# Norm scales applied in the weight splits, and the FoX query pieces split into halves

### Which function is being tuned?

```python
def rmsnorm(x, g):
    y = x * lax.rsqrt(jnp.mean(x * x, axis=-1, keepdims=True) + EPS)
    return y * g

h = rmsnorm(x, g_mix[layer])
proj = h @ w_in[layer]
qa, ka, va, qf, kf, vf, fl, qm, gl = jnp.split(proj, SPLIT_POINTS, axis=-1)
# A: sliding-window attention with sinks and T5 bias; B: FoX; C: attention into 256 memory tokens
ya = swa_attention(rms(qa), rms(ka), va, sink_swa, rel_bias) @ w_o_swa
yf = forgetting_attention(rms(qf), rms(kf), vf, log_sigmoid(fl + b_forget)) @ w_o_fox
mk, mv = jnp.split(rmsnorm(mem, g_mem) @ w_mem_kv, 2, axis=-1)
ym = memory_attention(rms(qm), rms(mk), mv) @ w_o_mem
gates = sigmoid(gl + b_gate).reshape(B, S, 3, D_MODEL)
x = x + (gates[:, :, 0] * ya + gates[:, :, 1] * yf + gates[:, :, 2] * ym) @ w_out
u = square(relu(rmsnorm(x, g_mlp) @ w_mlp_up))
x = x + u @ w_mlp_down
```

### What was edited?

The scaling steps on GpSimd and VectorE go away. Each split of a weight piece that meets scaled tokens now carries the scale, once for each group of 128 features that the piece spans: one part for kv and gate, two for qf, memk and memv, four for swakv. qf is no longer in WHOLE: its four pieces are split in the last key block and multiplied as `three`. qa and qm stay whole, and x_whole gets its scale by a second operation on GpSimd, for which the queries wait (WHOLE_STEPS is 2). Steps beside the queries move by about one piece.

```diff
-WHOLE = [n for n, piece in enumerate(PIECES) if piece[0] in ("qf", "qa", "qm")]
+WHOLE = [n for n, piece in enumerate(PIECES) if piece[0] in ("qa", "qm")]
@@ AFTER
-    ("qf", 3): [("raw", J_QF), ("turn", "job", 7), ("ssq", J_QF)],
-    ("qa", 0): [("decay_mm",), ("lay_keys", 0), ("lay_keys", 1), ("exp_table",)],
-    ("qa", 1): [("decay_rows",), ("gate_bias",)],
-    ("qa", 2): [("dup", J_QF), SPLIT],
-    ("qa", 3): [],
-    ("qm", 0): [("raw", J_QA), SPLIT, ("turn", "job", J_QF)],
+    ("qf", 3): [("raw", J_QF)],
+    ("qa", 0): [("turn", "job", 7), ("ssq", J_QF)],
+    ("qa", 1): [("decay_mm",), ("lay_keys", 0), ("lay_keys", 1), ("exp_table",)],
+    ("qa", 2): [("decay_rows",), ("gate_bias",)],
+    ("qa", 3): [("dup", J_QF), SPLIT],
+    ("qm", 0): [("raw", J_QA), SPLIT],
     ("qm", 1): [SPLIT],
-    ("qm", 2): [("decay_second",), SPLIT],
+    ("qm", 2): [("turn", "job", J_QF), ("decay_second",), SPLIT],
...
-    ("gate", 1, 4): [SPLIT, ("prev_gain",)],
+    ("gate", 1, 4): [SPLIT],
...
-    ("gate", 2, 2): [SPLIT, ("x_prev",), ("mem_gain", 0)],
-    ("gate", 2, 3): [("gather", 7), ("out", 7), ("dup", J_QM), SPLIT, ("mem_gain", 1)],
+    ("gate", 2, 2): [SPLIT, ("x_prev",)],
+    ("gate", 2, 3): [("gather", 7), ("out", 7), ("dup", J_QM), SPLIT],
@@ make_timeline, last key block
-            beside = {0: [("turn", "job", 5), ("ssq", 6)], 1: [("x_whole",)], 3: [("dup", 6)], 5: [("aug_heads",)],
-                      6: [("turn", "job", 6)], 7: [SPLIT] * len(WHOLE) + [("kvout", 7), ("ssq", 7)]}
+            beside = {0: [("turn", "job", 5), ("ssq", 6)], 1: [("x_whole",)], 3: [("dup", 6), SPLIT], 4: [SPLIT], 5: [("aug_heads",), SPLIT],
+                      6: [("turn", "job", 6), SPLIT], 7: [SPLIT] * len(WHOLE) + [("kvout", 7), ("ssq", 7)]}
@@ block_program
-        WHOLE_STEPS = 1
+        WHOLE_STEPS = 2
+        def scaled_parts(n, first=0):
+            kind, *a = PIECES[n]
+            at, parts = {"kv": (G_MIX + a[0], 1), "qf": (G_MIX + 2 * a[-1], 2), "gate": (G_MIX + a[-1], 1), "swakv": (G_MIX + 4 * a[0], 4), "memk": (G_MEM + 2 * a[0], 2),
+                         "memv": (G_MEM + 2 * a[0], 2), "up": (G_MLP + a[-1], 1)}.get(kind, (None, 1))
+            wide = width(n) // parts
+            return [(slice(i * wide if i else first, (i + 1) * wide), None if at is None else vecs[:, at + i:at + i + 1]) for i in range(parts)]
@@ tensor, use
-                            landed = w(n, slice(kk * BANK, (kk + 1) * BANK))[2]
-                            last = mm(bank, x_whole[:, k], landed, start=k == 0, stop=k == KD - 1)
+                            if n in WHOLE:
+                                landed = w(n, slice(kk * BANK, (kk + 1) * BANK))[2]
+                                last = mm(bank, x_whole[:, k], landed, start=k == 0, stop=k == KD - 1)
+                            else:
+                                last = three(bank, *own(k), *weights(n, kk * BANK, BANK), k == 0, k == KD - 1)
@@ gpsimd
                         gp.tensor_tensor(x_whole, xt_own.hi.bitcast(F32), xt_own.lo.bitcast(F32), ALU.add).then_inc(x_whole_done, 1)
+                        pool.wait_ge(x_whole_done, 1)
+                        gp.tensor_tensor(x_whole, x_whole, gain(G_MIX, KD, P), ALU.mult).then_inc(x_whole_done, 1)
-                    elif what == "x" and tuple(a) in POOL_GAINS:
-                        ...
-                        gp.tensor_tensor(xt(j).landed[:, ks], xt(j).landed[:, ks], gain(G_MIX + ks.start, 2, P), ALU.mult
-                                         ).then_inc(x_gained_pool, 1)
-                    elif what == "prev_gain":
-                        pool.wait_ge(prev_landed, 16)
-                        gp.tensor_tensor(xt_prev.landed, xt_prev.landed, gain(G_MIX, KD, P), ALU.mult).then_inc(c_gained, 1)
-                    elif what == "mem_gain":
-                        ...
-                        gp.tensor_tensor(mem_t.landed[:, ks], mem_t.landed[:, ks], gain(G_MEM + 4 * half, 4, M), ALU.mult).then_inc(c_gained, 1)
@@ scalar, split
-                            copy(hi, landed).then_inc(w_first_hi, 1)
+                            copy(hi, landed, scale=vecs[:, G_MIX:G_MIX + 1]).then_inc(w_first_hi, 1)
...
-                        if PIECES[n][0] == "up":
-                            copy(hi, landed, scale=up_gain(n)).then_inc(w_hi_done, 1)
-                        else:
-                            copy(hi, landed).then_inc(w_hi_done, 1)
+                        for cut, scale in scaled_parts(n, 0 if n else W_FIRST.stop):
+                            hi, _, landed = w(n, cut)
+                            last = copy(hi, landed, **({} if scale is None else {"scale": scale}))
+                        last.then_inc(w_hi_done, 1)
@@ vector, x and split
-                        if tuple(a) not in POOL_GAINS:
-                            tt(part_of[2], part_of[2], gain(G_MIX, ks.stop, P), ALU.mult).then_inc(x_gained, 1)
...
-                            tt(lo, landed, hi.bitcast(F32), ALU.subtract).then_inc(w_first_lo, 1)
+                            lo_of(lo, landed, vecs[:, G_MIX:G_MIX + 1], hi).then_inc(w_first_lo, 1)
...
-                        lo_of(lo, landed, up_gain(n) if PIECES[n][0] == "up" else None, hi).then_inc(w_lo_done, 1)
+                        for cut, scale in scaled_parts(n, 0 if n else W_FIRST.stop):
+                            hi, lo, landed = w(n, cut)
+                            last = lo_of(lo, landed, scale, hi)
+                        last.then_inc(w_lo_done, 1)
```

More of the change, by code:

```diff
@@ L496, in block_program @@
         x_whole_done = sem("x_whole_done")
-        x_gained, x_gained_pool, x_hi, x_lo, x_squared, x_stat = (sem(f"x_{k}") for k in ("gained", "gained_pool", "hi", "lo", "squared", "stat"))
+        x_hi, x_lo, x_squared, x_stat = (sem(f"x_{k}") for k in ("hi", "lo", "squared", "stat"))
         w_landed = [sem(f"w_landed{i}") for i in range(PLACES + len(ROOMS))]
@@ L512, in block_program @@
         prev_landed, mem_landed, bias_landed, bias_ready = sem("prev_landed"), sem("mem_landed"), sem("bias_landed"), sem("bias_ready")
-        c_gained, c_hi, c_lo = sem("c_gained"), sem("c_hi"), sem("c_lo")
+        c_hi, c_lo = sem("c_hi"), sem("c_lo")
         swav_hi, swav_lo, memv_hi, memv_lo = sem("swav_hi"), sem("swav_lo"), sem("memv_hi"), sem("memv_lo")
@@ L520, in gain @@
             return vecs[:, at:at + count].unsqueeze(2).to_broadcast([P, count, tokens])
-        def up_gain(n):
-            at = G_MLP + PIECES[n][2]
-            return vecs[:, at:at + 1]
+        def scaled_parts(n, first=0):
[4 more added lines that the diff above has]
+            return [(slice(i * wide if i else first, (i + 1) * wide), None if at is None else vecs[:, at + i:at + i + 1]) for i in range(parts)]
         index = {piece: n for n, piece in enumerate(PIECES)}
@@ L545, in xt @@
             return xt_own if j == 0 else xt_slot[(j - 1) % 2]
-        POOL_GAINS = [(j, part) for part in range(4) for j in range(2)][1:]
         X_PART = [slice(k, k + 2) for k in range(0, KD, 2)]
@@ L1120, in _ @@
                         pool.wait_ge(aug_done, 1)
-                    elif what == "x" and tuple(a) in POOL_GAINS:
-                        j, half = a
-                        ks = X_PART[half]
-                        pool.wait_ge(xt_first[j][half], 16)
-                        gp.tensor_tensor(xt(j).landed[:, ks], xt(j).landed[:, ks], gain(G_MIX + ks.start, 2, P), ALU.mult
-                                         ).then_inc(x_gained_pool, 1)
-                    elif what == "prev_gain":
-                        pool.wait_ge(prev_landed, 16)
-                        gp.tensor_tensor(xt_prev.landed, xt_prev.landed, gain(G_MIX, KD, P), ALU.mult).then_inc(c_gained, 1)
-                    elif what == "mem_gain":
-                        half, = a
-                        ks = slice(4 * half, 4 * half + 4)
-                        pool.wait_ge(mem_landed, 16)
-                        gp.tensor_tensor(mem_t.landed[:, ks], mem_t.landed[:, ks], gain(G_MEM + 4 * half, 4, M), ALU.mult).then_inc(c_gained, 1)
                     elif what == "mlp_stat":
@@ L1156, in _ @@
                 copy(warm[:], minus_half[:, 0:1])
-                act.wait_ge(vecs_landed, 16)
                 for what, *a in TIMELINE:
@@ L1160, in _ @@
                         ks, count = x_part(*a)
-                        if tuple(a) in POOL_GAINS:
-                            act.wait_ge(x_gained_pool, POOL_GAINS.index(tuple(a)) + 1)
+                        if a[0] < 2:
+                            act.wait_ge(xt_first[a[0]][a[1]], 16)
                         else:
-                            act.wait_ge(x_gained, max(count - len(POOL_GAINS), 1))
+                            act.wait_ge(xt_landed[(a[0] - 1) % 2], 16 * (a[0] // 2))
                         if a[0] >= 3:
@@ L1178, in _ @@
                             hi, _, landed = w(0, W_FIRST)
+                            act.wait_ge(vecs_landed, 16)
```

(15 more changed lines are left out.)

### What does the profiler show before the change?

One profiled execution on the slowest core, in us unless ns is written; L12 is line 12 of the kernel. 1 busy time (PEld: TensorE's weight loads), 2 busy tenths in 40 slices (PEclk: granted clock), 3 DMA queues, 4 the chain that ended last, 5 costly groups with the idle time before them and its releaser, 6 DMA issues.

```text
span 375.8 us, 5265 instructions; the slowest of 8 cores (372.7 to 375.8 us)
## 1 busy us (share of the span) xinstructions
PE 356.5 (95%) x1896; PEld 301.4 (80%) x1896; DVE 296.9 (79%) x386; ACT 245.3 (65%) x359; POOL 72.6 (19%) x85
## 2 busy tenths in 40 slices
PE   5899999999999999999988999899999999999995
PEld 5798989999985468888868788787777888888873
DVE  1666564565567998799889986998989999997892
ACT  2557464364537468597669885863859989776780
POOL 2414243685342400003052202000001000000000
PEclk9899999999999999999999999999999999999999
DMA  7991341566899999897898995599999999999921
GB/s 122 289 312 72 116 154 43 182 212 167 250 274 274 296 282 260 230 325 205 236 338 290 205 293 149 159 295 334 266 323 328 291 326 308 311 324 327 341 98 57
DMA packets 32998, 90.78 MB, mean 242 GB/s; under 512 B 3587, under 2 KB 6828, under 8 KB 32716
## 3 DMA queue, kind: packets, MB, share of 16 engines
q1 hardware_dynamic: 30428, 85.20, 74.8%
q10 hardware_dynamic: 2544, 5.24, 5.3%
HBM read 87.80 MB, written 2.11 MB: 239 GB/s over the span
## 4 chain that ended last, share of the span: by engine, by line
PE 46%; DVE 21%; DMA 12%; POOL 6%; issue 5%; ACT 5%; SPq 3%; ACTq 0%; POOLq 0%; DVEq 0%
PE psum L648 12%; PE psum L649 12%; PE psum L650 12%; DVE w_lo L1360 6%; DMA w_landed<-in_w_mlp_down 5%; DMA xt_slot_landed<-in_x_feat 5%; PE psum L882 4%; PE psum L744 3%; POOL head_rstd L1065 2%; DVE dup L1454 2%; DMA row_slot<-in_x_rows 2%; ACT w_hi L1144 1%; POOL decay L1094 1%; POOL head_rstd L1063 1%; PE psum L713 1%
## 5 line engine op out<-in xcount | busy, mean ns | idle before, releaser
L1360 DVE TENSOR_TENSOR w_lo<-w_landed,w_hi 128x1024 fp32r<-128x1024 f32 (+2 forms) x94 | 114.7, 1247 | 11.4 <-ACT w_hi L1144 11.0
L1144 ACT ACTIVATE w_hi<-w_landed 128x1024 fp32r<-128x1024 f32 (+2 forms) x95 | 96.4, 1050 | 17.4 <-DMA w_landed<-in_w_in 9.1
L648 PE MATMUL psum<-w_hi,xt_slot_hi 128*128 128x384 f32 x168 | 55.2, 328 | 1.3 <-DVE xt_slot_lo L1398 0.9
L650 PE MATMUL psum<-w_hi,xt_slot_lo 128*128 128x384 f32 x168 | 54.2, 323 | 0.0
L649 PE MATMUL psum<-w_lo,xt_slot_hi 128*128 128x384 f32 x168 | 54.2, 323 | 0.0
L1361 DVE SCALAR_TENSOR_TENSOR w_lo<-w_landed,vecs,w_hi 128x1024 fp32r<-128x1024 f32 x32 | 39.4, 1279 | 3.6 <-ACT w_hi L1144 3.5
L1144 ACT ACTIVATE w_hi<-w_landed,vecs 128x1024 fp32r<-128x1024 f32 x32 | 34.9, 1146 | 4.7 <-DMA w_landed<-in_w_mlp_up 2.8
L1063 POOL TENSOR_SCALAR head_rstd<-head_ssq 128x8 f32<-128x8 f32 (+1 forms) x13 | 10.1, 779 | 127.9 <-DVE head_ssq L1441 127.8
L648 PE MATMUL psum<-w_hi,xt_own_hi 128*128 128x512 f32 (+3 forms) x80 | 30.5, 381 | 4.2 <-DVE w_lo L1404 2.1
L648 PEld LDWEIGHTS psum<-w_hi,xt_slot_hi 128*128 128x128 f32 x168 | 32.0, 190 | 2.1 <-DVE xt_slot_lo L1398 1.1
L649 PEld LDWEIGHTS psum<-w_lo,xt_slot_hi 128*128 128x128 f32 x168 | 32.0, 191 | 0.0
(11 more groups left out here) (251 smaller groups left out, 761.2 us busy)
## 6 DMA issues: line engine op xcount, KB each, us to landing
w_landed<-in_w_in SPq DMA_DIRECT2D x38, 512.0 KB, 7.0
w_landed<-in_w_mlp_up SPq DMA_DIRECT2D x32, 512.0 KB, 20.4
w_landed<-in_w_mlp_down SPq DMA_DIRECT2D x32, 512.0 KB, 20.2
w_landed<-in_w_mem_kv SPq DMA_DIRECT2D x8, 512.0 KB, 11.5
w_landed<-in_w_out SPq DMA_DIRECT2D x8, 512.0 KB, 12.4
w_landed<-in_w_in SPq DMA_DIRECT2D x7, 516.0 KB, 12.1
row_slot<-in_x_rows SPq DMA_DIRECT2D x7, 512.0 KB, 7.4
xt_slot_landed<-in_x_feat SPq DMA_DIRECT2D x6, 512.0 KB, 5.3
```

The source lines that it names most:

```text
L648: mm(out, a_hi, b_hi, start=first, stop=False)
L650: return mm(out, a_lo, b_hi, start=False, stop=last)
L1144: copy = lambda out, src, **scale: nc.scalar.activation(out, src, ACT.Copy, **scale)
L1360: return tt(out, psum_part, hi.bitcast(F32), ALU.subtract)
```

### What were the times without the change?

| what | value |
|---|---|
| time, median of 3 (lowest to highest) | 377.27 us (376.45 to 387.84) |
| time of the profiled execution | 377.56 us |
| span of the profiled execution, slowest core | 375.8 us (8 cores: 372.7 to 375.8) |
| TensorE busy | 356.5 us, 95% |
| TensorE idle in 160:200, 200:240, 240:280 us | 2.48, 1.55, 1.67 us |
| VectorE busy | 296.9 us, 79%; in the same stretches 37.42, 34.77, 37.84 of 40 us |
| ScalarE busy | 245.3 us, 65% |
| GpSimd busy | 72.6 us, 19% |
| granted TensorE clock, mean of the cores | 0.986 to 0.999; 0.83 from 10 to 20 us |
| last key block, then qf | qf starts at 110.33 us |
| x_whole on GpSimd | at 105.35 us, 2.40 us |
| scaling of mem_t on GpSimd | at 195.06 us, 4.19 us for two halves |
| mean split of 128x1024: VectorE unscaled, scaled | 1247, 1279 ns |
| the same on ScalarE | 1050, 1146 ns |

### What was expected?

The prediction took TensorE's own work and its few waits as the bound, not VectorE's load. Its terms, -1.4 - 0.9 - 0.8 - 1.7 + 1.5 + 0.7 = -2.6 us, led from 377.3 to 374.7 us, range 371.5 to 378.5 us.

### Faster or slower?

Change in run time: +0.49%.

The changed kernel takes 378.32 us (median of 9 runs, 377.64 to 380.9) against 377.1 us before in the same series; the ratio is 1.0049, 95% interval 1.0026 to 1.0073. It is slower by half a per cent. The forecast was 374.7 us, so the time fell into the range (371.5 to 378.5 us), but on the other side of no change.

What follows compares the result with a forecast made beforehand.

Steps and rivals of the forecast that it cites:

- TensorE's own work and the few waits count, not the load of VectorE.: From the key blocks on, TensorE is busy 95% of the span, so its work and waits set the time, not VectorE.
- The FoX products in halves save 1.4 us.: FoX queries on TensorE: eight products, each 0.18 us cheaper as three in halves than in 32 bits, -1.4 us.
- The third and fourth split come late and cost 1.5 us.: Last key block, VectorE: FoX splits behind a slow dup and beside GpSimd's second product come 1 to 2 us late, +1.5 us.
- The strongest way to the other side: GpSimd's second product slows all four FoX splits, decay chain slips, queries wait 5 us: 380 us; no separate chance given.
- Start and third token block, -1.7 us.: Without token scaling, TensorE waits 0.9 us less for the first weight split and 0.8 us less for the third token block.
- The dup of a query job in the memory stage, -1.7 us.: Memory stage: TensorE's 2.2 us wait for a query dup shrinks as the GpSimd scaling beside it goes away, -1.7 us.
- The dearer splits, +0.7 us.: Scaled splits cost 0.06 to 0.1 us more each, several parts more; VectorE nearly full from 160 to 280 us, +0.7 us.

### Why was the prediction wrong?

**The main cause.** Splitting the FoX query pieces gave TensorE less to do and VectorE more, in a stretch where VectorE had too little room for it. With the scales folded into the splits and these pieces left whole the kernel took 373.8 us, ratio 0.9919 to the kernel before; with the pieces split it took 378.3 us, ratio 1.0049. So by the ratios the split costs 1.3%, 4.9 us, and turns a gain of 3.1 us into a loss. The stretch on VectorE runs from the sum of squares of the seventh key block to the maximum of the first FoX scores. VectorE was busy for 28.5 of its 34.9 us before and is busy for 35.8 of 39.2 us in the changed kernel: 7.3 us more work, of which its gaps could take in 3 us. Counted from that sum of squares, the first FoX scores are taken up 4.3 us later, on every core alike. TensorE waits 2.6 us for the FoX splits, and then 1.4 us for the first head's probabilities.

**"TensorE's own work and the few waits count, not the load of VectorE."** This is the step that failed. It was read from the waits of the kernel before, where TensorE waited only 0.8 us between the key blocks and the first score. But VectorE was busy there for 23.4 of 26.1 us, and in the changed kernel for 27.6 of 28.9 us (stretch, its length, busy time of PE, PEld, DVE, ACT and POOL, core 1 of each):

```profile
108.20:134.30 26.10, 25.26 (x84) 12.64 (x83) 23.43 (x38) 16.11 (x25) 6.40 (x5) 1.00 0.90 269
```

```profile
106.30:135.20 28.90, 25.22 (x93) 13.85 (x92) 27.61 (x45) 17.73 (x27) 6.41 (x5) 1.00 0.80 242
```

The absence of waits showed that the two engines were nearly level, not that VectorE had room. The trace of before showed this already.

**The FoX products in halves save 1.4 us.** The size was right: a whole product took 0.88 us and three in halves 0.70 us apart. Yet with the FoX pieces split in the kernel before, and nothing folded, the time was 377.8 us, ratio 1.0018 (1.0006 to 1.0031): the stretch on VectorE took 36.6 us and not 34.9, and the gate stage (from the first FoX score to the first product of the window keys) 66.5 us and not 64.9. The saving never reached the end.

**The third and fourth split come late and cost 1.5 us.** For these two it was about right: TensorE waited 0.44 and 1.33 us. It also waited 0.83 us for the first one, which was not counted. What was left out altogether is that everything queued behind the splits, the forget decay chain, the queries' dup (the scaling of their heads) and the first scores' maximum, is late as well, up to the gate stage, which took, with the scales folded, 63.3 us with the FoX pieces split and 61.8 us with them whole. With two of the splits moved ahead of a key block's dup the kernel took 379.0 us, ratio 1.0048 as without the move: TensorE waited 3.2 us for the dup instead. This order didn't help; another was not tried.

**The strongest way to the other side** was that GpSimd's second whole-tile operation slows the splits and the decay chain slips: it was put at 380 us, and it is what happened, smaller. It slowed the first two pieces from 2.73 to 4.37 us; without it the time from the last key product to the first score fell from 29.0 to 27.2 us, and the ratio from 1.0049 to 1.0009. The Trainium skill (SBUF — State Buffer, Who interferes with whom) says that a VectorE instruction with two inputs in SBUF contends with a GpSimd instruction that reads SBUF, and that the later one waits until the first has finished. The traces agree, to 0.2 us: a dup that takes 0.69 us alone took 2.88 us when it began 0.07 us after a GpSimd sum of 2.40 us. With the pieces whole the same second operation did no harm: a 32-row cast took 2.27 instead of 0.68 us in a gap, and the stretch stayed at 34.9 us. The price of a collision depends on whether the engine has a gap to lose.

**Start and third token block, -1.7 us.** The sum came out near, the working did not. The wait for the third token block, 0.8 us in the mean of the cores, is gone. The 0.9 us off the wait for the first weight split did not come: in the key blocks TensorE waited 3.2 us for weight splits before, 3.3 us in the changed kernel and 3.8 us with the folding alone. The last key product started at 107.8 us instead of 108.9 in the changed kernel, and at 107.3 us with the folding alone. Where the rest of that gain comes from is open.

**The dup of a query job in the memory stage, -1.7 us.** The mechanism was right. The wait fell from 2.2 to 0.9 us, 1.3 us; but the same GpSimd scaling had also held up the two splits behind it (4.05 us for two before, where 2.35 is usual), and with the folding alone the gate stage, in which this wait stands, went from 64.9 to 61.8 us, 3.1 us. How much of that comes from the two splits no run separates.

**The dearer splits, +0.7 us.** About right, but a second loss beside them was missing. (A scaled split was taken as 0.06 to 0.1 us dearer; the table of before has 0.03 us on VectorE and 0.10 us on ScalarE.) Each memory piece takes 1.26 us on ScalarE in two scaled parts and 1.07 us in one. The window and memory stages together took 35.9 us against 34.1 us before, 1.8 us more; with one part for each of their pieces they took 34.1 us again, and the ratio went from 1.0049 to 1.0005. On the four cores on which ScalarE waited for no memory weight piece the loss was 0.9 us, the dearer splits; on the other four it waited 1.5 to 2.5 us for one to land, and there the memory pieces took 29.6 to 30.7 us instead of 28.4 us.

What stays open: why the part from the memory pieces to the end is 0.5 us shorter in all seven other kernels than in the kernel before, and why memory weight pieces land late on some cores once the scales are folded.

### What carries over to other kernels?

Before work is moved off an engine, look how full the receiving engine is in that very stretch, from the first moved step to the point where both engines meet again; "nobody waits for it" may mean that it is just level. Here the gaps took in 3 of the 7.3 us put on it, and what came after they were gone (0.5, 0.5 and 1.6 us) lengthened the stretch whole; moving two steps forward only renamed the wait. Two changes that each look harmless can spend the same slack: here a second GpSimd operation was free while VectorE had a gap, and cost 1.6 us once the splits had filled it.

### What did the runs show of the hardware?

- A GpSimd sum or product of 128x1024 (2.2 to 2.4 us) held up the VectorE instruction that began beside it until it was nearly done, whichever stood there: a dup of 0.69 us took 2.88 us, half a split (128x512) of 0.74 us took 2.38 us, four such halves 6.65 us beside two GpSimd operations, and a cast of 32x1024 with a single input 2.27 instead of 0.68 us.
- Three pieces of 128x1024, one behind the other, take 2.96 us on ScalarE as plain copies, 3.22 us with a scale from a column, and 3.78 us as six scaled halves; two pieces on VectorE take 2.35 us unscaled, 2.47 us scaled and 2.73 us as scaled halves. The scale is cheap, the second instruction costs about twice as much.
- The length of the stretch on VectorE was equal to 0.1 us on all eight cores in seven of the eight kernels, while whole spans differed by 5 us: a stage that waits for no transfer, read on all cores, can resolve what whole times can't.
